# Another order of the splits, copies and silus in the fast feed-forward's pair loop

## The chip, the cores and the metric

The kernel runs on one NeuronCore of a Trainium2 chip: TensorE (matmuls), VectorE, ScalarE, GpSimd and SyncE, which here issues the DMAs of the weights. The metric is device time in microseconds, here of one core. Fp32 operands are multiplied as pairs of fp32r parts, high and low.

## The reference, cut to what matters

Two blocks of two layers, 512 tokens, width 1024. The changed code is the feed-forward, which stands six times in the program: twice in the first block (`swiglu`, behind a layer norm) and four times in the second (behind an RMS norm).

```python
D_FF = D_FF_2 = 2816
def swiglu(x, w13, w2):
    a, b = jnp.split(x @ w13, 2, axis=-1)
    return (jax.nn.silu(a) * b) @ w2
def swiglu_2(x, w_gate, w_up, w_down):
    return (jax.nn.silu(x @ w_gate) * (x @ w_up)) @ w_down
# first block:  x = layer_norm(ALPHA * x + swiglu(x, w13, w2))
# second block: h = h + 0.5 * swiglu_2(rmsnorm(h, g), w_gate, w_up, w_down)
```

## The kernel before

Activations lie transposed, [feature, token], in eight tiles of 128 x 512. A product in full precision is three matmuls: high x high, low x high, high x low. Each weight tile comes from HBM into one of four slots `w_raw`; ScalarE casts it to its high part, VectorE subtracts that to get the low part.

Class `Seven` forms the gate and up projections by a Strassen-like scheme with seven half-size products in place of eight. One n is a pair of 128-row output tiles of gate (n even) or of up (n odd). Its seven products are named A11, A12, A22 (weight blocks as they are) and S1 to S4 (sums of blocks); each is 4 x 3 matmuls of 256 columns (`pe_product`, L902 to L908; its matmuls are L905 to L907). For each product ScalarE makes `part_high` (`act_part`, L999) and VectorE `part_low` (`dve_part`, L1101); VectorE also forms the weight sums S1 to S4 (`dve_sum`, L1121). The results are four quarters of gate or up, named 11, 22, 21 and 12:

- a bank Y gathers A11, then S2, then S3, then A22. ScalarE copies it out after A11 (copy 1), after S2 (copy 2) and after S3 (copy 3) (`act_copy`, L1010). TensorE can't run A22 of n before copy 3 of n, S2 before copy 1, or S3 before copy 2.
- VectorE's joins (`dve_join`, L1136) add a copy and a bank: 11, 22 and 12. Quarter 21 is read from bank Y.
- for gate (n even), in stages behind an RMS norm VectorE multiplies each quarter by rstd (`dve_scale`, L1150), then ScalarE takes its silu (`act_silu`, L1026). In the two stages behind a layer norm there is no scale.
- for up (n odd), VectorE multiplies a quarter by the gated one (`dve_multiply`, L1162). When a tile t of hidden (0 or 1) is whole, ScalarE casts its high part (`act_hidden`, L1031) and VectorE subtracts (`dve_hidden`, L1168).

A stage has three phases f; their n are 0 to 5, 6 to 13 and 14 to 19 (two tiles of n<0 are done classically at the start of the stage). A phase is the pair loop and then the down projection of its hidden tiles (L191 to L193). The order on each engine is written out by hand: `pe_pairs` (TensorE: in iteration n A11, A12 of n, A22 of n-1, S2 of n, S4 of n-1, S1, S3 of n), `act_pairs` and `dve_pairs`. The engines keep in step by counting semaphores; each engine runs its queue in order, so that whatever stands behind a waiting instruction waits too. SyncE refills a slot of `w_raw` once the parts of it are split (`sync_pairs`): the tile of n+2 follows A22's low part of n.

At the start of an RMS stage (`rms_ffn_stage`) four classical weight groups c = 0 to 3 run on TensorE, while ScalarE and VectorE form the sums of activations (`t_a` to `t_d`, T sums) that the seven products read. `act_high(2, 2)` and `dve_low(2, 2)` are the split of weight group 2.

Of the kernel before, what the change touches and what calls it, by code (L numbers as in the profile page):

```python
# [738 lines left out]
class Seven:  # L739
# [296 lines left out]
    def act_pairs(self, act, S, f, opening=None):  # L1036
        a, b = self.first[f], self.last[f]
        c = self.classic + DT * f
        for n in range(a, b + 1):
            up = n % 2  # L1040
            self.act_copy(act, S, 1, n)
            if n == 0 and opening:
                opening()
            if up and n - 2 >= a:
                self.act_hidden(act, S, f, n - 2, 0)
            if n < b:
                self.act_part(act, S, "A11", n + 1)
            else:
                self.act_high(act, S, c, self.down_at[f])
            if n == a:  # L1050
                self.act_copy(act, S, 2, n)
            if n > a and up:
                self.act_silu(act, S, "22", n - 1)
            if n < b:
                self.act_part(act, S, "A12", n + 1)
            self.act_part(act, S, "A22", n)
            if n > a:
                self.act_copy(act, S, 2, n)
            if n < b:
                self.act_part(act, S, "S2", n + 1)  # L1060
            else:
                self.act_high(act, S, c + 1, self.down_at[f] + 1)
            if n > a:
                if up:
                    self.act_silu(act, S, "21", n - 1)
                else:
                    self.act_hidden(act, S, f, n - 1, 1)
            if not up:
                self.act_silu(act, S, "11", n)
            self.act_part(act, S, "S4", n)  # L1070
            if n > a and up:
                self.act_silu(act, S, "12", n - 1)
            if n < b:
                self.act_part(act, S, "S1", n + 1)
                self.act_copy(act, S, 3, n)
                self.act_part(act, S, "S3", n + 1)
# [109 lines left out]
    def dve_pairs(self, dve, S, f, opening=None):  # L1186
        a, b = self.first[f], self.last[f]
        c = self.classic + DT * f
        for n in range(a, b + 1):
# [6 lines left out]
            if n > a:  # L1196
                self.dve_part(dve, S, "S3", n)
                self.dve_join(dve, S, "22", n - 1)
            if up and n - 2 >= a:
                self.dve_hidden(dve, S, f, self.group(n - 2), 0)  # L1200
            if n < b:
                self.dve_part(dve, S, "A11", n + 1)
            else:
                self.dve_low(dve, S, c, self.down_at[f])
            if n > a:
                if up:
                    self.dve_scale(dve, S, "22", n - 1)
                else:
                    self.dve_multiply(dve, S, "22", n - 1)
            if n < b:  # L1210
                self.dve_part(dve, S, "A12", n + 1)
            self.dve_join(dve, S, "11", n)
            self.dve_part(dve, S, "A22", n)
            if not up:
                self.dve_scale(dve, S, "11", n)
            if n > a:
# [11 lines left out]
            if n > a and not up:  # L1228
                self.dve_hidden(dve, S, f, self.group(n - 1), 1)
# [5 lines left out]
            if n > a:  # L1235
                if up:
                    self.dve_scale(dve, S, "12", n - 1)
                else:
                    self.dve_multiply(dve, S, "12", n - 1)
            if n < b:  # L1240
                self.dve_part(dve, S, "S1", n + 1)
        self.dve_join(dve, S, "22", b)
# [186 lines left out]
def rms_ffn_stage(nc, C, scale, gain, split=False, summed=None, after=None, p_dram=None):  # L1429
# [8 lines left out]
    with ExitStack() as ctx:  # L1438
# [12 lines left out]
        with stage(nc, Seven.SEMS + " x_high x_low x_scaled row_sums table_in logged rstd_in gate_gated out_scaled "  # L1451
# [37 lines left out]
            def _(act):  # L1489
# [11 lines left out]
                for q in range(4):  # L1501
# [3 lines left out]
                    if q == (2 if split else 1):  # L1505
                        V.act_high(act, S, 2, 2)
# [4 lines left out]

                act.wait_ge(S.t_sums, 1)
# [38 lines left out]
            def _(dve):  # L1551
# [20 lines left out]
                V.dve_low(dve, S, 2, 2)  # L1572
# [3 lines left out]
                for q in range(4):  # L1576
                    nc.vector.scalar_tensor_tensor(t_c[:, q, :], C.h[:, 4 + q, late], gain(4 + q), t_c[:, q, :],
                                                   ALU.mult, ALU.subtract).then_inc(S.t_sums, 1)
                gate(0)
# [2649 lines left out]
```

## Time and profile before

| | |
|---|---|
| time, median of 3 runs | 3605.2 us (3603.13 to 3606.12) |
| profiled execution | 3603.13 us, its span 3601.3 us |
| busy: VectorE, ScalarE, GpSimd | 2507.5 (70%), 1667.0 (46%), 191.7 (5%) |
| TensorE weight loads | 2913.2 (81%) |
| granted TensorE clock, mean | 0.994 |

How to read it: busy is the time in which an engine has an instruction in hand. A wait row gives who waited, for whose result, us in total, times and the longest. In the timeline a row is one instruction or a few alike, with its start from the beginning of the span; in square brackets stands how long the engine was idle ahead of it and who ended that. An instruction can begin a little before the one ahead of it ends, so the distance of starts is what it costs its queue.

### The profile page before, as it was taken

How to read it: one execution, taken by the hardware profiler on the slowest of the kernel's cores; microseconds unless marked ns; L12 is line 12 of the kernel's file. 1: busy time of each engine (PE TensorE's matmuls, PEld its weight loads, DVE VectorE, ACT ScalarE, POOL GpSimd, SP SyncE). 2: the span in 40 equal slices, each digit the busy share in tenths (PEclk: the TensorE clock that was granted, in tenths of full speed). 3: DMA queues.
4: the chain of work that ended last, by engine and by line, in shares of the span. 5: the costliest groups of instructions: out<-in, count | busy, mean ns of one | idle time of the engine just before them, and what ended most of it. 6: DMA issues, size and time to landing. Idle time of an engine off the chain costs nothing. (4 is left out here: it accounts for less than half of the span.)

```text
span 3601.3 us, 53818 instructions
## 1 busy us (share of the span) xinstructions
PE 3424.6 (95%) x20064; PEld 2913.2 (81%) x20088; DVE 2507.5 (70%) x4235; ACT 1667.0 (46%) x3012; POOL 191.7 (5%) x162
## 2 busy tenths in 40 slices
PE   9999999999999998999999999999999999999998
PEld 7787789977778996898876689887898886688885
DVE  3386867766686677687576778676786666787775
ACT  4343534445463446353444544355443434553354
POOL 0001000010200000000100000002000001000002
PEclk9999999999999999999999999999999999999999
DMA  4201233222123332232320233322233220232222
GB/s 146 87 1 36 83 96 104 90 87 65 48 81 97 101 94 69 94 100 89 97 65 14 76 100 95 94 85 85 94 94 98 91 84 18 60 99 89 94 87 77
DMA packets 85072, 293.78 MB, mean 82 GB/s; under 512 B 9424, under 2 KB 12240, under 8 KB 84560
## 3 DMA queue, kind: packets, MB, share of 16 engines
q1 hardware_dynamic: 84240, 289.31, 25.3%
q8 instruction: 162, 2.65, 0.3%
q10 hardware_dynamic: 576, 1.05, 0.1%
q14 instruction: 94, 0.77, 0.1%
HBM read 288.22 MB, written 2.10 MB: 81 GB/s over the span
## 5 line engine op out<-in xcount | busy, mean ns | idle before, releaser
L905 PE MATMUL bank<-x_high,part_high 128*128 128x256 f32 x1920 | 551.5, 287 | 59.0 <-ACT sq_sum_and_last L1010 33.6
L907 PE MATMUL bank<-x_high,part_low 128*128 128x256 f32 x1920 | 543.8, 283 | 0.0
L906 PE MATMUL bank<-x_low,part_high 128*128 128x256 f32 x1920 | 543.8, 283 | 0.0
L191 PE MATMUL bank<-hidden_high,w_high 128*128 128x512 f32 x1056 | 416.0, 394 | 33.0 <-DVE w_low L1095 33.0
L905 PEld LDWEIGHTS bank<-x_high,part_high 128*128 128x128 f32 x1920 | 368.3, 192 | 73.0 <-ACT sq_sum_and_last L1010 39.9
L192 PE MATMUL bank<-hidden_low,w_high 128*128 128x512 f32 x1056 | 414.1, 392 | 0.0
L193 PE MATMUL bank<-hidden_high,w_low 128*128 128x512 f32 x1056 | 413.3, 391 | 0.0
L905 PE MATMUL bank<-t_high,part_high 128*128 128x256 f32 x1440 | 409.6, 284 | 0.0
L906 PE MATMUL bank<-t_low,part_high 128*128 128x256 f32 x1440 | 408.0, 283 | 0.0
L907 PE MATMUL bank<-t_high,part_low 128*128 128x256 f32 x1440 | 407.7, 283 | 0.0
L191 PE MATMUL bank<-x_high,w_high 128*128 128x512 f32 x936 | 372.8, 398 | 20.7 <-DVE w_low L157 7.2
L157 DVE TENSOR_TENSOR w_low<-w_raw,w_high 128x1024 fp32r<-128x1024 f32 (+3 forms) x155 | 181.9, 1173 | 301.6 <-ACT w_high L152 301.6
L1101 DVE TENSOR_TENSOR part_low<-w_raw,part_high 128x512 fp32r<-128x512 f32 x480 | 326.1, 685 | 65.0 <-ACT part_high L999 64.0
L906 PEld LDWEIGHTS bank<-x_low,part_high 128*128 128x128 f32 x1920 | 368.7, 192 | 1.2
L907 PEld LDWEIGHTS bank<-x_high,part_low 128*128 128x128 f32 x1920 | 368.6, 192 | 0.0
L192 PE MATMUL bank<-x_low,w_high 128*128 128x512 f32 x936 | 365.1, 390 | 0.0
L193 PE MATMUL bank<-x_high,w_low 128*128 128x512 f32 x936 | 364.9, 390 | 0.0
L989 ACT CAST w_high<-w_raw 128x1024 fp32r<-128x1024 f32 (+2 forms) x166 | 161.1, 977 | 368.8 <-PE bank L193 365.2
L999 ACT CAST part_high<-w_raw 128x512 fp32r<-128x512 f32 x480 | 283.4, 616 | 23.6 <-PE bank L907 23.4
L905 PEld LDWEIGHTS bank<-t_high,part_high 128*128 128x128 f32 x1440 | 276.9, 192 | 2.8 <-ACT sq_sum_and_last L1010 2.7
L906 PEld LDWEIGHTS bank<-t_low,part_high 128*128 128x128 f32 x1440 | 276.9, 192 | 0.0
L907 PEld LDWEIGHTS bank<-t_high,part_low 128*128 128x128 f32 x1440 | 276.9, 192 | 0.0
(620 smaller groups left out, 6671.1 us busy)
## 6 DMA issues: line engine op xcount, KB each, us to landing
w_raw<-in_stream SPq DMA_DIRECT2D x477, 512.0 KB, 3.5
w_raw<-in_stream SPq DMA_DIRECT2D x64, 384.0 KB, 3.2
w_raw<-in_stream SPq DMA_DIRECT2D x4, 576.0 KB, 3.6
dft_positions<-in_dft SPq DMA_DIRECT2D x2, 1024.0 KB, 4.8
w_raw<-in_stream SPq DMA_DIRECT2D x16, 128.0 KB, 2.1
out<-result SPq DMA_DIRECT2D x4, 512.0 KB, 2.7
h<-in_x ACTq DMA_DIRECT2D x4, 256.0 KB, 6.3
h<-in_x SPq DMA_DIRECT2D x4, 256.0 KB, 6.9
```

The source lines that it names most:

```text
L157: self.nc.vector.tensor_tensor(self.lo[:, j % 2, 0:size], self.raw[:, j % RAW_SLOTS, 0:size], self.hi[:, j % 2, 0:size].bitcast(F32), ALU. ...
L191: nc.tensor.matmul(out, lhs[0], rhs[0], start=start, stop=False)
L192: nc.tensor.matmul(out, lhs[0], rhs[1], start=False, stop=False)
L193: return nc.tensor.matmul(out, lhs[1], rhs[0], start=False, stop=stop)
L905: nc.tensor.matmul(out, self.hi[:, s, at], x[0], start=start and q == 0, stop=False, skip_group_check=True)
L906: nc.tensor.matmul(out, self.hi[:, s, at], x[1], start=False, stop=False, skip_group_check=True)
L907: mm = nc.tensor.matmul(out, self.lo[:, s, at], x[0], start=False, stop=stop and q == 3, skip_group_check=True)
L989: self.nc.scalar.copy(W.hi[:, self.slot(c), 0:W.sizes[g]], W.raw[:, g % RAW_SLOTS, 0:W.sizes[g]]).then_inc(S.high_ready, 1)
L999: self.nc.scalar.copy(self.shaped(kind, self.hi[:, self.SLOT[kind], :]), self.source(kind, n)).then_inc(S.part_high, 1)
L1101: self.nc.vector.tensor_tensor(self.shaped(kind, self.lo[:, s, :]), self.source(kind, n), self.shaped(kind, self.hi[:, s, :]).bitcast(F32) ...
```

## The change

No instruction is added or dropped; some change places in `act_pairs`, `dve_pairs` and the start of `rms_ffn_stage`. "up" is n odd. The core of the diff:

```diff
@@ act_pairs
         for n in range(a, b + 1):
             up = n % 2
+            if n > a:
+                self.act_copy(act, S, 3, n - 1)
             self.act_copy(act, S, 1, n)
             ...
-            if up and n - 2 >= a:
-                self.act_hidden(act, S, f, n - 2, 0)
             ...
             if n < b:
                 self.act_part(act, S, "A12", n + 1)
+            if not up:
+                self.act_silu(act, S, "11", n)
             self.act_part(act, S, "A22", n)
             if n > a:
+                if up:
+                    self.act_silu(act, S, "21", n - 1)
+                else:
+                    self.act_hidden(act, S, f, n - 1, 1)
                 self.act_copy(act, S, 2, n)
             ...
-            if n > a:
-                if up:
-                    self.act_silu(act, S, "21", n - 1)
-                else:
-                    self.act_hidden(act, S, f, n - 1, 1)
-            if not up:
-                self.act_silu(act, S, "11", n)
             self.act_part(act, S, "S4", n)
             ...
             if n < b:
                 self.act_part(act, S, "S1", n + 1)
-                self.act_copy(act, S, 3, n)
+            if n > a and not up:
+                self.act_hidden(act, S, f, n - 1, 0)
+            if n < b:
                 self.act_part(act, S, "S3", n + 1)
@@ dve_pairs
             if n > a:
-                self.dve_part(dve, S, "S3", n)
                 self.dve_join(dve, S, "22", n - 1)
-            if up and n - 2 >= a:
-                self.dve_hidden(dve, S, f, self.group(n - 2), 0)
             if n < b:
                 self.dve_part(dve, S, "A11", n + 1)
-            else:
-                self.dve_low(dve, S, c, self.down_at[f])
-            if n > a:
-                if up:
-                    self.dve_scale(dve, S, "22", n - 1)
-                else:
-                    self.dve_multiply(dve, S, "22", n - 1)
+            if n > a and up:
+                self.dve_scale(dve, S, "22", n - 1)
             if n < b:
                 self.dve_part(dve, S, "A12", n + 1)
+            if n > a and not up:
+                self.dve_multiply(dve, S, "22", n - 1)
             self.dve_join(dve, S, "11", n)
-            self.dve_part(dve, S, "A22", n)
+            if n == b:
+                self.dve_low(dve, S, c, self.down_at[f])
             if not up:
                 self.dve_scale(dve, S, "11", n)
+            self.dve_part(dve, S, "A22", n)
             ...
-            if n > a and not up:
-                self.dve_hidden(dve, S, f, self.group(n - 1), 1)
             self.dve_part(dve, S, "S4", n)
             ...
             if n < b:
                 self.dve_part(dve, S, "S1", n + 1)
+            if n > a and not up:
+                self.dve_multiply(dve, S, "12", n - 1)
+                self.dve_hidden(dve, S, f, self.group(n - 1), 1)
+            if n < b:
+                self.dve_part(dve, S, "S3", n + 1)
+            if n > a and not up:
+                self.dve_hidden(dve, S, f, self.group(n - 1), 0)
@@ rms_ffn_stage, ScalarE: act_high(2, 2) from between the scalings of x to
   behind all eight; VectorE: dve_low(2, 2) from ahead of the first T sum to
   behind the four L1577
```

What the order of the built programs shows, in an RMS stage. ScalarE, an even iteration in the middle of a phase, before, from copy 1 on: `part_high` is a cast of `act_part` (from `part_sums`: S1, S2, S3; from `w_raw`: the A and S4), L1010 a copy, L1026 a silu, L1031 the cast of hidden.

```order
L1010 COPY sq_sum_and_last<-bank 128x256
L999 CAST part_high<-w_raw 128x512 x3
L1010 COPY sq_sum_and_last<-bank 128x256
L999 CAST part_high<-part_sums 128x512
L1031 CAST hidden_high<-hidden_and_gated 128x512
L1026 ACTIVATE hidden_and_gated<-hidden_and_gated 128x256
L999 CAST part_high<-w_raw 128x512
L999 CAST part_high<-part_sums 128x512
L1010 COPY sq_sum_and_last<-bank 128x256
L999 CAST part_high<-part_sums 128x512
```

The same stretch now, from copies 3 and 1:

```order
L1010 COPY sq_sum_and_last<-bank 128x256 x2
L999 CAST part_high<-w_raw 128x512 x2
L1026 ACTIVATE hidden_and_gated<-hidden_and_gated 128x256
L999 CAST part_high<-w_raw 128x512
L1031 CAST hidden_high<-hidden_and_gated 128x512
L1010 COPY sq_sum_and_last<-bank 128x256
L999 CAST part_high<-part_sums 128x512
L999 CAST part_high<-w_raw 128x512
L999 CAST part_high<-part_sums 128x512
L1031 CAST hidden_high<-hidden_and_gated 128x512
L999 CAST part_high<-part_sums 128x512
L1010 COPY sq_sum_and_last<-bank 128x256 x2
```

The silu went ahead of the third cast (A22), the first cast of hidden ahead of copy 2 and the cast of S2, the second one ahead of the cast of S3, and copy 3 behind that cast.

VectorE, the middle of an even iteration, before: `part_low` is a subtract of `dve_part`, L1136 a join, L1150 a scale, L1162 a multiply.

```order
L1162 TENSOR_TENSOR hidden_and_gated<-hidden_and_gated 128x256
L1101 TENSOR_TENSOR part_low<-w_raw,part_high 128x512
L1136 TENSOR_TENSOR hidden_and_gated<-sq_sum_and_last,bank 128x256
L1101 TENSOR_TENSOR part_low<-w_raw,part_high 128x512
L1150 TENSOR_TENSOR hidden_and_gated<-hidden_and_gated,rstd 128x256
L1162 TENSOR_TENSOR hidden_and_gated<-bank,hidden_and_gated 128x256
```

And now (the file is a line longer here, so that L1137 is the join):

```order
L1102 TENSOR_TENSOR part_low<-w_raw,part_high 128x512 x2
L1163 TENSOR_TENSOR hidden_and_gated<-hidden_and_gated 128x256
L1137 TENSOR_TENSOR hidden_and_gated<-sq_sum_and_last,bank 128x256
L1151 TENSOR_TENSOR hidden_and_gated<-hidden_and_gated,rstd 128x256
L1102 TENSOR_TENSOR part_low<-w_raw,part_high 128x512
L1163 TENSOR_TENSOR hidden_and_gated<-bank,hidden_and_gated 128x256
```

The scale went ahead of A22's subtract and stands directly behind its join.

VectorE, the end of an even iteration and the beginning of the odd one, before (L1121 with `part_sums<-w_raw` and `part_sums<-part_sums,w_raw` are the sums S1 and S2 that begin an iteration, L1168 the subtract of hidden):

```order
L1136 TENSOR_TENSOR hidden_and_gated<-sq_sum_and_last,bank 128x256
L1121 TENSOR_TENSOR w_raw<-w_raw,part_sums 128x2x256
L1162 TENSOR_TENSOR hidden_and_gated<-hidden_and_gated 128x256
L1101 TENSOR_TENSOR part_low<-part_sums,part_high 128x512
L1121 TENSOR_TENSOR part_sums<-w_raw 128x512
L1121 TENSOR_TENSOR part_sums<-part_sums,w_raw 128x512
L1101 TENSOR_TENSOR part_low<-part_sums,part_high 128x512
L1136 TENSOR_TENSOR hidden_and_gated<-sq_sum_and_last,bank 128x256
L1168 TENSOR_TENSOR hidden_low<-hidden_and_gated,hidden_high 128x512
```

And now:

```order
L1137 TENSOR_TENSOR hidden_and_gated<-sq_sum_and_last,bank 128x256
L1122 TENSOR_TENSOR w_raw<-w_raw,part_sums 128x2x256
L1102 TENSOR_TENSOR part_low<-part_sums,part_high 128x512
L1163 TENSOR_TENSOR hidden_and_gated<-hidden_and_gated 128x256
L1169 TENSOR_TENSOR hidden_low<-hidden_and_gated,hidden_high 128x512
L1102 TENSOR_TENSOR part_low<-part_sums,part_high 128x512
L1169 TENSOR_TENSOR hidden_low<-hidden_and_gated,hidden_high 128x512
L1122 TENSOR_TENSOR part_sums<-w_raw 128x512
L1122 TENSOR_TENSOR part_sums<-part_sums,w_raw 128x512
L1137 TENSOR_TENSOR hidden_and_gated<-sq_sum_and_last,bank 128x256
```

Both subtracts of hidden and the subtract of S3 went to the end of the even iteration, ahead of the next sums.

## Rows read from the trace of the kernel before

**Rows 1.** The page, busy time: us, share of the span, instructions.

```profile
PE 3424.6 (95%) x20064; PEld 2913.2 (81%) x20088; DVE 2507.5 (70%) x4235; ACT 1667.0 (46%) x3012; POOL 191.7 (5%) x162
```

**Rows 2.** Waits of TensorE, whole span: for whom, us, times, longest.

```profile
PE bank L905 <- ACT sq_sum_and_last L1010: 33.6, 31, 1.3
...
PE bank L905 <- DVE hidden_and_gated L1136: 11.6, 14, 2.7
```

**Rows 3.** Windows of an RMS and a layer-norm phase; TensorE's wait in the first.

```profile
2182.50:2273.00 90.50, 86.55 (x692) 84.61 (x691) 75.36 (x144) 46.34 (x100) 0.00 (x0) 1.00 0.32 100
1140.50:1225.70 85.20, 85.09 (x692) 84.16 (x691) 69.91 (x127) 47.47 (x100) 0.00 (x0) 1.00 0.34 106
...
PE bank L905 <- ACT sq_sum_and_last L1010: 3.6, 3, 1.3
```

**Rows 4.** All waits of VectorE in two pairs of iterations, 2204.9 to 2248.8.

```profile
DVE part_low L1101 <- ACT part_high L999: 4.0, 4, 1.0
```

**Rows 5.** Timeline of VectorE in the RMS phase: start, duration, instruction, idle before.

```profile
2226.88 0.69 DVE L1121 TENSOR_TENSOR part_sums<-w_raw 128x512 f32<-128x512 f32 x1
2227.70 0.69 DVE L1121 TENSOR_TENSOR part_sums<-part_sums,w_raw 128x512 f32<-128x512 f32 x1
2228.32 0.68 DVE L1101 TENSOR_TENSOR part_low<-part_sums,part_high 128x512 fp32r<-128x512 f32 x1
2228.92 0.41 DVE L1136 TENSOR_TENSOR hidden_and_gated<-sq_sum_and_last,bank 128x256 f32<-128x256 f32 x1
2229.25 0.68 DVE L1101 TENSOR_TENSOR part_low<-w_raw,part_high 128x512 fp32r<-128x512 f32 x1
...
2232.06 0.41 DVE L1162 TENSOR_TENSOR hidden_and_gated<-bank,hidden_and_gated 128x256 f32<-128x256 f32 x1
...
2236.78 0.69 DVE L1121 TENSOR_TENSOR part_sums<-w_raw 128x512 f32<-128x512 f32 x1
...
2240.35 0.42 DVE L1150 TENSOR_TENSOR hidden_and_gated<-hidden_and_gated,rstd 128x256 f32<-128x256 f32 x1
2241.76 0.69 DVE L1101 TENSOR_TENSOR part_low<-w_raw,part_high 128x512 fp32r<-128x512 f32 x1 [0.99 <-ACT part_high L999]
...
2248.84 0.69 DVE L1121 TENSOR_TENSOR part_sums<-w_raw 128x512 f32<-128x512 f32 x1
```

**Rows 6.** Timeline of ScalarE in the same pair of iterations.

```profile
2229.61 0.37 ACT L1010 COPY sq_sum_and_last<-bank 128x256 f32<-128x256 f32 x1 [0.82 <-PE bank L907]
2229.88 0.62 ACT L999 CAST part_high<-part_sums 128x512 fp32r<-128x512 f32 x1
2232.51 0.62 ACT L1031 CAST hidden_high<-hidden_and_gated 128x512 fp32r<-128x512 f32 x1 [2.00 <-DVE hidden_and_gated L1162]
...
2240.80 0.42 ACT L1026 ACTIVATE hidden_and_gated<-hidden_and_gated 128x256 f32<-128x256 f32 x1 [3.48 <-DVE hidden_and_gated L1150]
2241.13 1.12 ACT L999 CAST part_high<-w_raw 128x512 fp32r<-128x512 f32 x2
```

**Rows 7.** Timeline of TensorE: A22 of n=9; last S3, RMS; last S3, layer norm.

```profile
2226.44 0.38 PE L905 MATMUL bank<-x_high,part_high 128*128 128x256 f32 x1 [1.25 <-ACT sq_sum_and_last L1010]
...
2264.41 0.28 PE L905 MATMUL bank<-t_high,part_high 128*128 128x256 f32 x1
...
1217.16 0.28 PE L905 MATMUL bank<-t_high,part_high 128*128 128x256 f32 x1
```

**Rows 8.** Timeline of VectorE, iterations 6 and 7: A22's subtract, next S1 sum.

```profile
2188.86 0.69 DVE L1101 TENSOR_TENSOR part_low<-w_raw,part_high 128x512 fp32r<-128x512 f32 x1
...
2193.46 0.69 DVE L1121 TENSOR_TENSOR part_sums<-w_raw 128x512 f32<-128x512 f32 x1 [0.44 <-DMA w_raw<-in_stream]
```

**Rows 9.** Timeline at the start of an RMS stage: VectorE, then TensorE's first part.

```profile
2054.38 1.23 DVE L1574 TENSOR_TENSOR w_raw<-sq_sum_and_last,part_sums 128x1024 f32<-128x1024 f32 x1 [0.39 <-ACT sq_sum_and_last L1503]
...
2058.96 1.22 DVE L1095 TENSOR_TENSOR w_low<-w_raw,w_high 128x1024 fp32r<-128x1024 f32 x1
...
2068.57 0.36 PE L905 MATMUL bank<-x_high,part_high 128*128 128x256 f32 x1 [1.31 <-DVE part_low L1101]
```

More of the change, by code:

```diff
@@ L1234, in dve_pairs @@
                 self.dve_sum(dve, S, "S4", n + 1)
[L1235 to L1239, printed above, removed]
+            if n > a and up:
+                self.dve_scale(dve, S, "12", n - 1)
             if n < b:
                 self.dve_part(dve, S, "S1", n + 1)
+            if n > a and not up:
[5 more added lines that the diff above has]
+                self.dve_hidden(dve, S, f, self.group(n - 1), 0)
         self.dve_join(dve, S, "22", b)
@@ L1504, in _ @@
                                              scale=gain(q)).then_inc(S.x_scaled, 1)
-                    if q == (2 if split else 1):
-                        V.act_high(act, S, 2, 2)
                 def gate(t):
@@ L1510, in gate @@
                     nc.scalar.activation(gated[:, t, :], gated[:, t, :], ACT.Silu).then_inc(S.gate_gated, 1)
+                V.act_high(act, S, 2, 2)
                 act.wait_ge(S.t_sums, 1)
@@ L1570, in gate @@
                                             ALU.mult).then_inc(S.gate_ready, 1)
-                V.dve_low(dve, S, 2, 2)
                 dve.wait_ge(S.x_scaled, 8)
@@ L1578, in _ @@
                                                    ALU.mult, ALU.subtract).then_inc(S.t_sums, 1)
+                V.dve_low(dve, S, 2, 2)
                 gate(0)
```

## The prediction, written before the changed kernel ran

> **What bounds the kernel now.** I began with the page's busy times: TensorE is busy 95% of the span [rows 1], so a change in ScalarE's and VectorE's order can act only through TensorE's idle time. The waits, filtered to TensorE, are next: the largest inside the pair loop is 33.6 us for ScalarE's copy out of a bank (L1010) [rows 2]. The windows view of one phase of each kind of stage says where: the RMS phase lasts 90.5 us with VectorE busy 75.4, the layer-norm phase 85.2 us with 69.9 [rows 3], both of the same eight n and 56 products. Only the first has the copy's wait, three times, 3.6 us [rows 3].
>
> That wait names ScalarE. The timeline of VectorE in the RMS phase says something else. From one S1 sum (iteration n=10) to the same sum two iterations on, 2226.88 to 2248.84, are 21.96 us [rows 5], and within two such pairs VectorE waited four times, always for ScalarE's cast L999, 0.99 us at a time [rows 4, 5]; never for TensorE. And what does that cast wait for? VectorE's own multiplication L1150: ScalarE stood 3.48 us for it, then ran the silu, then the cast [rows 6]. So VectorE waits for its own result to come back through ScalarE. In these stages the pair of iterations is a closed loop of VectorE and ScalarE of 21.96 us, while TensorE needs 14 products x 12 matmuls x 0.12 us = 20.16 us (0.12 us is the distance between starts in its timeline; the 85.2 us window of 56 products bears it out, with 4 us of down-projection in it). TensorE's 1.25 us before A22 [rows 7] is where the surplus shows. In layer-norm stages the loop is shorter (no scaling by rstd) and TensorE sets 20.16.
>
> **The change, part by part.** Step sizes from rows 5: a 512-wide VectorE operation costs 0.60 us start to start, a 256-wide one 0.33, and one that needs the result of the one straight ahead about 0.2 more (2226.88 to 2227.70 is 0.82). ScalarE: a cast 0.5 start to start, 0.62 until its result is there, a copy 0.27, a silu 0.33 [rows 6]; a handover between the two 0.03 to 0.05. The hop "scale, silu, cast, subtract" took 1.41 us (2240.35 to 2241.76), of which VectorE's own step is 0.33: 1.08 us lost.
>
> No work is added or removed. What is new is which VectorE result stands ahead of which cast. Even iteration of an RMS stage, 9.90 us before (2226.88 to 2236.78 [rows 5]):
> - silu 11 now stands ahead of cast A22, and its scale ahead of VectorE's A22: a new hop, +1.08; scale directly behind its join, +0.20.
> - the cast of hidden (L1031, t=1) now stands ahead of copy 2 and cast S2. From multiply 21: 0.45 to ScalarE's start (2232.06 to 2232.51 [rows 5, 6]) + 0.52 + 0.27 + 0.62 + 0.03 = 1.89, where VectorE has 0.94 of work: +0.95.
> - the cast of hidden (t=0) now stands ahead of cast S3, itself behind multiply 12: 0.45 + 0.52 + 0.62 + 0.03 = 1.62 against 0.94: +0.68.
> - the subtract of hidden t=0 comes over from the odd iteration: +0.60. The S1 sum no longer stands directly behind the S1 part: -0.1.
> Sum 13.3. Odd iteration, 12.06 before: -0.60, -0.1, and silu 21 now ahead of copy 2 and cast S2: 0.46 + 0.33 + 0.27 + 0.62 + 0.03 = 1.71 against 1.27: +0.44. Sum 11.8. The two old hops of 1.08 stay. New pair: 25.1 us, +3.15, and TensorE waits 4.9 us in it. Copy 3 gets ahead of copy 1 and only one cast lies between it and its product, but this buys nothing, as its silu is late with VectorE.
>
> Layer-norm stages: no scales (-1.33), the silus 22 and 12 hang on joins with a 0.60 subtract or sum beneath (-0.6 each), silu 21 reads the bank (-0.44), the dependent step goes (-0.2). 25.1 - 3.2 = 21.9 a pair: over TensorE's 20.16, +1.8. The slack that hid VectorE there (before: about 19.0 by the same steps) is gone.
>
> One whole phase, n=6 to 13, RMS. In iteration 6 the new hop ends part A22 1.6 us later than 2188.86 [rows 8]; its buffer's refill releases the S1 sum of n=8 (the DMA wait before 2193.46 [rows 8], 3.9 us after A22's end): 12.6 us from the start of the phase. Odd iteration 7: 24.4. Two pairs: 74.7. In iteration 12, copy 3 stands behind the cast of S3, 12.4 us into the iteration: TensorE's A22 at 87.1, its last S3 four products (5.76) later at 92.8. Before it began 81.9 us in (2264.41 [rows 7]): +10.9. Phases of six n have one pair less: +7.7 each. The first phase opens with the classical group, and I take the same for it. Per RMS stage 26.3, four of them: 105 us. Layer norm, the same walk: 11.8, 21.0, 65.0, A22 at 76.9, last S3 at 82.6, where it was 76.7 (1217.16 [rows 7], from 1140.5): +5.9, the short phases +4.1; two stages: 28 us.
>
> The rest of a phase keeps its order: six tiles of the down projection cover the last copies (4.1 us), and VectorE has reached them. The two weight splits for the down projection move within the last iteration and are done 4 us before use.
>
> Start of an RMS stage: cast and subtract of split 2 go behind the T sums. VectorE's T sums began when ScalarE's scaling was done (2054.38 [rows 9]); they now start 0.9 earlier (twice the 0.5 of a half as wide cast), and then carry the subtract (1.22 us, about 1.13 start to start [rows 9]): +0.2. TensorE stalls 1.3 to 2.7 us at its third weight group, but behind it it waited anyway until 2068.57 for the first part [rows 9], and 0.2 late is all that is left. Ends: -0.9 (the earlier T sums alone) to +2.7 (the stall alone) a stage; I take 0.2, as the chain of VectorE ends last there. Four times: 1 us.
>
> The Trainium skill's page VectorE: DVE Perf Modes (The DRAIN you can't avoid) says that a semaphore between chained operations costs nothing extra. Rows 5 show 0.82 against 0.60 for a sum that waits for the sum ahead of it, so the row decides; by the rule the RMS pair would be 0.2 shorter, some 6 us over the kernel.
>
> Sum: 105 + 28 + 1 = 134 us on the profiled execution's 3603.1 (span 3601.3 and 1.8 around it), which is within 2.1 of the median 3605.2: 3738 us.
>
> **Rivals.** (a) Faster. The wait for copy 3 is what it says: ScalarE's order. Then taking the silu and hidden casts out from between removes the 33.6 us [rows 2] and nothing else moves: 3570. For it: TensorE's waits name nothing bigger in the loop, and VectorE is busy only 83% of the phase [rows 3]. Against: VectorE's idle 17% is its own hop; rows 4 have no wait of it for TensorE. Decides if VectorE's loop gets under 20.16. Chance 0.05. The Trainium skill's page Perfetto Trace Analysis (Identifying the Most-Contended Engine) takes the engine with the highest occupancy as the bottleneck; by that rule VectorE's order is free while TensorE is at 95% [rows 1] and this rival holds. Rows 4 and 5 speak against it: the less busy engine's loop is the longer one.
> (b) No change: the new hops fall into time in which VectorE would be idle and the A22 wait moves to another product. That needs all four new hops hidden; they are additive in an in-order queue. 0.03.
> (c) Slower by less: the casts ahead of copy 2 are hidden and only the silu hop at A22 counts: +1.2 a pair in RMS stages, none in layer norm, which has 1.1 spare: (4 + 3 + 3) pairs x 4 stages x 1.2 = 48, 3651. 0.12.
> (d) Slower by more: TensorE's stalls of 1.7 to 1.9 us, twice a pair, bring its clock to the lower level (1.2 GHz) for stretches. Half speed costs at most what TensorE has spare, 4.9 us in RMS but none in layer-norm stages and down projections; one lost microsecond a pair: 60 pairs, 3800. 0.10.
> The forecast itself: 0.70.
>
> **How the numbers follow.** Likeliest 3738. Its own range, with each new hop 20% off and the first phase unlike the others, is 3705 to 3765. Range for 8 in 10: the lower end reaches most of the way to (c), 3680; the upper towards (d), 3770. 0.2% is 7 us, about what can be told from no change. Faster 0.05 (a), same 0.03 (b), slower 0.92.
>
> **What would show it.** In the new profile: the S1 sums of an RMS phase 25.1 us apart every second iteration, those of layer norm 21.9; VectorE waiting for ScalarE's casts before parts A22, S2 and S3 of even iterations (1.1, 0.95, 0.7), with no wait for TensorE; TensorE idle before S3, A22 and S3 again, some 4.9 us a pair; the RMS phase of eight n 101 us long, the layer-norm one 91. I am wrong if the sums stand 20.2 apart (a), or if the casts of hidden run without VectorE waiting behind them (c).

## The result, and the profile after

The changed kernel takes 3738.1 us, the median of 4 runs (3735.7 to 3740.55), the kernel before 3605.7 beside it (4 runs): ratio 1.0363, interval 1.0344 to 1.0382. It is slower by 132 us; the forecast was 3738, and how much of that agreement is luck stands further down. The page of its profiled execution (3737.3 us of span) answers to [rows 1], and the waits of TensorE and of VectorE over the whole span to [rows 2]:

```profile
PE 3455.2 (92%) x20064; PEld 2918.8 (78%) x20088; DVE 2518.7 (67%) x4235; ACT 1658.2 (44%) x3012; POOL 191.9 (5%) x162
```

```profile
PE bank L905 <- ACT sq_sum_and_last L1010: 133.4, 145, 1.6
...
PE bank L905 <- DVE hidden_and_gated L1137: 17.3, 18, 2.2
```

```profile
DVE part_low L1102 <- ACT part_high L999: 221.5, 271, 2.2
```

The instruction counts are those of before. TensorE's wait for ScalarE's copies has grown from 33.6 to 133.4 us, in 145 places instead of 31; VectorE's wait for ScalarE's casts (L999) over the whole span has grown from 99.6 to 221.5 us. Read alone, TensorE's line blames the copies; what holds them stands on VectorE. Its timeline over two iterations of the same RMS phase, n=8 and n=9, answers to [rows 5] (lines of VectorE are one higher than before: L1102 is the subtract, L1137 a join, L1151 a scale, L1163 a multiply, L1169 the subtract of hidden):

```profile
2273.07 0.69 DVE L1122 TENSOR_TENSOR part_sums<-w_raw 128x512 f32<-128x512 f32 x1
2273.89 0.69 DVE L1122 TENSOR_TENSOR part_sums<-part_sums,w_raw 128x512 f32<-128x512 f32 x1
...
2276.37 0.41 DVE L1137 TENSOR_TENSOR hidden_and_gated<-sq_sum_and_last,bank 128x256 f32<-128x256 f32 x1
2276.81 0.42 DVE L1151 TENSOR_TENSOR hidden_and_gated<-hidden_and_gated,rstd 128x256 f32<-128x256 f32 x1
2278.23 0.69 DVE L1102 TENSOR_TENSOR part_low<-w_raw,part_high 128x512 fp32r<-128x512 f32 x1 [0.99 <-ACT part_high L999]
2278.84 0.42 DVE L1163 TENSOR_TENSOR hidden_and_gated<-bank,hidden_and_gated 128x256 f32<-128x256 f32 x1
2279.17 0.68 DVE L1122 TENSOR_TENSOR part_sums<-w_raw 128x512 f32<-128x512 f32 x1
2280.73 0.69 DVE L1102 TENSOR_TENSOR part_low<-part_sums,part_high 128x512 fp32r<-128x512 f32 x1 [0.88 <-ACT part_high L999]
...
2285.10 0.69 DVE L1102 TENSOR_TENSOR part_low<-part_sums,part_high 128x512 fp32r<-128x512 f32 x1 [0.60 <-ACT part_high L999]
...
2286.32 0.68 DVE L1122 TENSOR_TENSOR part_sums<-w_raw 128x512 f32<-128x512 f32 x1
...
2290.09 0.69 DVE L1102 TENSOR_TENSOR part_low<-w_raw,part_high 128x512 fp32r<-128x512 f32 x1 [0.99 <-ACT part_high L999]
...
2293.31 0.69 DVE L1102 TENSOR_TENSOR part_low<-part_sums,part_high 128x512 fp32r<-128x512 f32 x1 [0.33 <-ACT part_high L999]
...
2296.87 1.29 DVE L1102 TENSOR_TENSOR part_low<-part_sums,part_high 128x512 fp32r<-128x512 f32 x2 [0.99 <-ACT part_high L999]
2298.08 0.68 DVE L1122 TENSOR_TENSOR part_sums<-w_raw 128x512 f32<-128x512 f32 x1
```

From S1 sum to S1 sum are now 25.01 us, 13.25 for the even and 11.76 for the odd iteration (21.96 before). VectorE waits six times for a cast: the two old waits of 0.99 (2290.09, 2296.87) and four new ones, 0.99 behind scale 11, 0.88 behind multiply 21, 0.60 behind multiply 12, 0.33 in the odd iteration. ScalarE's timeline shows its side of the second and third:

```profile
2279.29 0.62 ACT L1031 CAST hidden_high<-hidden_and_gated 128x512 fp32r<-128x512 f32 x1 [1.09 <-DVE hidden_and_gated L1163]
2279.82 0.37 ACT L1010 COPY sq_sum_and_last<-bank 128x256 f32<-128x256 f32 x1
2280.08 0.62 ACT L999 CAST part_high<-part_sums 128x512 fp32r<-128x512 f32 x1
...
2283.93 0.62 ACT L1031 CAST hidden_high<-hidden_and_gated 128x512 fp32r<-128x512 f32 x1 [2.19 <-DVE hidden_and_gated L1163]
2284.46 0.61 ACT L999 CAST part_high<-part_sums 128x512 fp32r<-128x512 f32 x1
```

The cast of hidden waits for the multiply at 2278.84, then copy 2, then the cast of S2, whose end at 2280.70 frees VectorE's subtract at 2280.73: 1.89 us from multiply to subtract, as worked out. TensorE's part, the same two iterations, its four waits in them (S3, A22, S3, A22):

```profile
2280.23 0.39 PE L905 MATMUL bank<-t_high,part_high 128*128 128x256 f32 x1 [1.56 <-ACT sq_sum_and_last L1010]
2285.39 0.38 PE L905 MATMUL bank<-x_high,part_high 128*128 128x256 f32 x1 [0.59 <-ACT sq_sum_and_last L1010]
2292.81 0.39 PE L905 MATMUL bank<-t_high,part_high 128*128 128x256 f32 x1 [1.41 <-ACT sq_sum_and_last L1010]
2297.68 0.39 PE L905 MATMUL bank<-x_high,part_high 128*128 128x256 f32 x1 [0.30 <-ACT sq_sum_and_last L1010]
```

The windows of the two kinds of phase, an RMS one and a layer-norm one, answer to [rows 3] (us, busy time of PE, PEld, DVE, ACT and POOL, clock, DMA share, GB/s):

```profile
2249.00:2349.80 100.80, 88.39 (x692) 84.80 (x691) 76.42 (x144) 45.99 (x100) 0.00 (x0) 1.00 0.28 90
1163.90:1255.10 91.20, 86.59 (x692) 84.44 (x691) 69.61 (x127) 46.02 (x100) 0.00 (x0) 1.00 0.31 99
```

90.5 has become 100.8, 85.2 has become 91.2, and the granted clock is 1.00 in both. The four waits of TensorE add up to 1.56 + 0.59 + 1.41 + 0.30 = 3.86 us a pair.

### The profile page after: what moved, and what is told of

Read it like the earlier page. It is cut to its first block and busy times, and to the rows that moved or that the text cites. A ratio compares the mean times of both kernels' runs of the same rounds, so it can differ in the third digit from the quotient of the medians.

```text
span 3737.3 us, 53818 instructions
## 1 busy us (share of the span) xinstructions
PE 3455.2 (92%) x20064; PEld 2918.8 (78%) x20088; DVE 2518.7 (67%) x4235; ACT 1658.2 (44%) x3012; POOL 191.9 (5%) x162
## 5 line engine op out<-in xcount | busy, mean ns | idle before, releaser
L1102 DVE TENSOR_TENSOR part_low<-w_raw,part_high 128x512 fp32r<-128x512 f32 x480 | 323.9, 686 | 116.7 <-ACT part_high L999 116.7
L1026 ACT ACTIVATE hidden_and_gated<-hidden_and_gated 128x256 f32<-128x256 f32 x220 | 91.9, 418 | 497.1 <-DVE hidden_and_gated L1151 372.1
L1102 DVE TENSOR_TENSOR part_low<-part_sums,part_high 128x512 fp32r<-128x512 f32 x360 | 241.1, 687 | 104.9 <-ACT part_high L999 104.8
L999 ACT CAST part_high<-w_raw 128x512 fp32r<-128x512 f32 x480 | 287.1, 618 | 1.7 <-PE bank L907 1.2
```

Of the source, the lines that this page charges most:

```text
L999: self.nc.scalar.copy(self.shaped(kind, self.hi[:, self.SLOT[kind], :]), self.source(kind, n)).then_inc(S.part_high, 1)
L1026: self.nc.scalar.activation(self.gated[:, t, c], src, ACT.Silu).then_inc(S.quarter_gated, 1)
L1102: self.nc.vector.tensor_tensor(self.shaped(kind, self.lo[:, s, :]), self.source(kind, n), self.shaped(kind, self.hi[:, s, :]).bitcast(F32) ...
```

## The experiments

In each the comparison is with the kernel before, run on the same chip.

**One hop taken back at a time.** A hop is here one result of VectorE that goes through ScalarE before VectorE can go on. Four kernels, each the changed one with one new hop undone, two executions each. `e1_no_silu11`:

```diff
             if n < b:
                 self.act_part(act, S, "A12", n + 1)
-            if not up:
-                self.act_silu(act, S, "11", n)
             self.act_part(act, S, "A22", n)
...
+            if not up:
+                self.act_silu(act, S, "11", n)
             self.act_part(act, S, "S4", n)
```

> The changed kernel with silu 11 put back behind the cast of S2 on ScalarE; all else as changed. Theory (each new hop costs VectorE's in-order loop its own length): the wait of 1.0 us before part A22 of even n goes, 0.25 comes back at S4; RMS pair 24.2 us (25.0 in the changed kernel), layer-norm pair 21.1 (21.95), about ten even iterations a stage in six stages: 50 us less, 3688. Rival (the hops overlap, one of them sets the pair): the pair stays 25.0 and the time 3738.

`e2_no_hidden1` and `e4_no_silu21` put one call behind copy 2 and the cast of S2 again, as before:

```diff
             if n > a:
-                if up:
-                    self.act_silu(act, S, "21", n - 1)        # back in e4
-                else:
-                    self.act_hidden(act, S, f, n - 1, 1)      # back in e2
                 self.act_copy(act, S, 2, n)
```

> The changed kernel with the cast of hidden t=1 put back behind copy 2 and the cast of S2. Theory: the wait of 0.9 us before part S2 of even iterations goes; RMS pair 24.1, layer-norm pair 21.0; seven such iterations a stage: 40 us less, 3698. Rival (overlap): 3738.

> The changed kernel with silu 21 back behind copy 2 and the cast of S2. Theory: the wait of 0.33 us before part S2 in odd iterations of RMS stages goes; RMS pair 24.6, layer-norm pair 21.95 as it was; 12 us less, 3726. Rival (overlap): 3738.

`e3_no_hidden0` puts the cast and the subtract of hidden t=0 back into the odd iteration:

```diff
-            if n > a and not up:
-                self.act_hidden(act, S, f, n - 1, 0)
...
+            if up and n - 2 >= a:
+                self.act_hidden(act, S, f, n - 2, 0)    # behind copy 1; dve_hidden behind join 22
```

> The changed kernel with cast and subtract of hidden t=0 back in the odd iteration. Theory: the wait of 0.6 us before part S3 goes, and in layer-norm stages the subtract also fills the wait for silu 22 (0.5); RMS pair 24.3, layer-norm pair 20.8; 19 + 16 us less, 3703. Rival (overlap): 3738.

Measured (the pair is the distance of S1 sums in each trace):

| | time, us | ratio (interval) | pair RMS | pair layer norm |
|---|---|---|---|---|
| changed kernel | 3738.1 | 1.0363 (1.0344 to 1.0382) | 25.01 | 21.95 |
| silu 11 back | 3684.4 | 1.0217 (1.0187 to 1.0247) | 24.15 | 21.1 |
| hidden t=1 back | 3696.1 | 1.0249 (1.0220 to 1.0279) | 24.14 | 21.1 |
| hidden t=0 back | 3703.0 | 1.0269 (1.0239 to 1.0298) | 24.31 | 20.75 |
| silu 21 back | 3725.4 | 1.0331 (1.0301 to 1.0361) | 24.60 | 21.96 |

Each came within 4 us of its expectation. All four hops carry cost, and silu 21 only in RMS stages, where it hangs on a scale. The four savings don't simply add: in time they come to 144 us, where all four together gave 118 (below). In RMS stages they are 2.84 of the 3.05 us by which the pair had grown; in layer-norm stages they are 2.90 us, though the pair stands only 1.79 above TensorE's 20.16.

**One hop alone.** `e7_silu11_only` is the kernel before with scale 11 and silu 11 moved ahead of A22's subtract and cast.

```diff
+            if not up:
+                self.act_silu(act, S, "11", n)
             self.act_part(act, S, "A22", n)
...
+            if not up:
+                self.dve_scale(dve, S, "11", n)
             self.dve_part(dve, S, "A22", n)
-            if not up:
-                self.dve_scale(dve, S, "11", n)
```

> The kernel before with scale 11 and silu 11 alone moved ahead of A22's subtract and cast. Theory: RMS pair 21.96 + 1.28 = 23.2, layer-norm pair 19.0 + 1.1 = 20.1, still under TensorE's 20.16 and so unchanged; 40 iterations x 1.28, 3650 to 3656. Rival (TensorE's products set the pair and cover the hop): 3605.

Measured: 3657.1 us (two executions), 1.0139 (1.0119 to 1.0159), a microsecond over the range. The pair is what the hop says, 2232.53 to 2255.71 or 23.18 us, and VectorE has a third kind of 0.99 us wait in it, at A22's subtract:

```profile
2232.53 0.69 DVE L1121 TENSOR_TENSOR part_sums<-w_raw 128x512 f32<-128x512 f32 x1
...
2238.30 0.69 DVE L1101 TENSOR_TENSOR part_low<-w_raw,part_high 128x512 fp32r<-128x512 f32 x1 [0.99 <-ACT part_high L999]
...
2248.63 0.69 DVE L1101 TENSOR_TENSOR part_low<-w_raw,part_high 128x512 fp32r<-128x512 f32 x1 [0.99 <-ACT part_high L999]
...
2254.98 0.69 DVE L1101 TENSOR_TENSOR part_low<-part_sums,part_high 128x512 fp32r<-128x512 f32 x1 [0.99 <-ACT part_high L999]
2255.71 0.69 DVE L1121 TENSOR_TENSOR part_sums<-w_raw 128x512 f32<-128x512 f32 x1
```

The layer-norm pair went to 20.03 us on VectorE, under TensorE's 20.16 as expected; yet the layer-norm phases, counted as free, were 8.5 us longer in sum over the six (443.9 against 435.4): rival (c)'s "none in layer norm" was too low.

**The copy alone.** `e6_copy3` is the kernel before with copy 3 behind the cast of S3.

```diff
-                self.act_copy(act, S, 3, n)
                 self.act_part(act, S, "S3", n + 1)
+                self.act_copy(act, S, 3, n)
```

> The kernel before with copy 3 put behind the cast of S3, nothing else. Theory: TensorE's wait before A22 grows by the cast's 0.5 us, but the RMS pair is VectorE's loop and stays 21.96; its other spare time shrinks: 3605 to 3607. Rival (the wait for copy 3 sets the pair, as the wait table reads): 28 waits x 0.5 = 14 us more, 3619, pair 22.5.

Measured: 3611.8 us, 1.0015 (1.0004 to 1.0027). The pair stays, 21.98 us, so the loop doesn't run through the copy. But it isn't free, and the time is above the 3605 to 3607 of the theory: TensorE's wait for L1010 is 47.8 us instead of 33.6, and the twelve RMS phases took 921.7 us instead of 915.9.

**All four hops back.** `e5_no_new_hop` undoes the four above; there remain copy 3 behind the cast of S3, the earlier subtract of S3, scale 11 ahead of A22's subtract, the subtract of hidden t=1 behind multiply 12, multiply 22 behind the subtract of A12, the first down weight's subtract behind join 11, and the start of the stage.

> The changed kernel with all four put back (silu 11, silu 21, both casts of hidden and the subtract of t=0); what stays is copy 3 behind the cast of S3, the subtract of S3 ahead of the sums, scale 11 ahead of A22's subtract and the start of the RMS stages. Theory: the pair is 21.9 us in RMS stages and 20.16 in layer-norm stages again, 3606 us, level with the kernel before. Rival (what stays costs by itself): 3615 or more.

A miss: 3620.0 us, 1.0032 (1.0021 to 1.0044), 14 above 3606 and 12 above the kernel before as run beside it. The hops carry nine tenths of the loss (118 of 132 us), not all. Two things stand in its trace, whose RMS pair is 22.26 us. VectorE waits once more in each even iteration, before the subtract of S4; and TensorE's stall at A22 has grown from 1.25 [rows 7] to 1.79 us, with a clock of 0.98 in the two RMS phases shown here, one of six n and one of eight. In order: VectorE, ScalarE, TensorE, two windows.

```profile
2233.81 0.42 DVE L1163 TENSOR_TENSOR hidden_and_gated<-bank,hidden_and_gated 128x256 f32<-128x256 f32 x1
...
2235.74 0.69 DVE L1102 TENSOR_TENSOR part_low<-w_raw,part_high 128x512 fp32r<-128x512 f32 x1 [0.32 <-ACT part_high L999]
```

```profile
2234.26 0.62 ACT L1031 CAST hidden_high<-hidden_and_gated 128x512 fp32r<-128x512 f32 x1
2234.79 0.41 ACT L1026 ACTIVATE hidden_and_gated<-hidden_and_gated 128x256 f32<-128x256 f32 x1
2235.11 0.60 ACT L999 CAST part_high<-w_raw 128x512 fp32r<-128x512 f32 x1
```

```profile
2361.57 0.38 PE L905 MATMUL bank<-x_high,part_high 128*128 128x256 f32 x1 [1.79 <-ACT sq_sum_and_last L1010]
```

```profile
2317.10:2386.20 69.10, 65.62 (x518) 64.51 (x517) 55.64 (x106) 34.76 (x74) 0.00 (x0) 0.98 0.29 89
2184.20:2275.50 91.30, 87.49 (x692) 85.91 (x692) 75.47 (x144) 46.94 (x100) 0.00 (x0) 0.98 0.31 99
```

From multiply 21 (2233.81) run the cast of hidden, silu 11 and the cast of S4, 1.93 us in all; since the subtract of hidden t=1 had left, VectorE had only 1.2 us of work and its own 0.42 beneath. Two kernels told the two apart. `e9_hidden_low_back` puts that subtract back:

```diff
+            if n > a and not up:
+                self.dve_hidden(dve, S, f, self.group(n - 1), 1)
             self.dve_part(dve, S, "S4", n)
...
                 self.dve_multiply(dve, S, "12", n - 1)
-                self.dve_hidden(dve, S, f, self.group(n - 1), 1)
```

> The kernel with all four new hops taken out (3620.0 us), and VectorE's subtract of hidden t=1 back in its old place, ahead of the subtract of S4. In that kernel's trace VectorE waits 0.32 us before the subtract of S4 in every even iteration: from multiply 21 (2233.81) ScalarE's cast of hidden, silu 11 and cast S4 take 1.93 us, and VectorE has two 0.60 steps less beneath than before, since the subtract of hidden went behind multiply 12. Theory A (this wait is the excess over 3606): pair of an RMS stage 22.26 - 0.32 = 21.94 us, 10 pairs in 4 stages, 12.8 us less: 3607 us, at most 3612 with what copy 3 alone cost (5.7). Rival B (the excess is copy 3's late place, with TensorE's longer stalls and the stretches of lower clock behind them): 3616 to 3620.

`e10_copy3_back` puts copy 3 back ahead of the cast of S3, and leaves the wait:

```diff
-            if n > a:
-                self.act_copy(act, S, 3, n - 1)
             self.act_copy(act, S, 1, n)
...
                 self.act_part(act, S, "S1", n + 1)
+                self.act_copy(act, S, 3, n)
                 self.act_part(act, S, "S3", n + 1)
```

> The kernel with all four new hops taken out (3620.0 us), and copy 3 back ahead of cast S3. Theory A (the excess is VectorE's 0.32 us wait before the subtract of S4): the pair stays 22.26, and only the 5.7 us come back that copy 3 behind cast S3 cost when it was moved alone: 3614 to 3618. Rival B (copy 3 and the clock are the whole excess): 3604 to 3608, and about 10 stretches of lower clock in place of 18.

Measured: 3605.3 us, 0.9993 (0.9984 to 1.0002), and 3609.0 us, 1.0009 (1.0000 to 1.0018), 12 runs each. The same two windows, of `e9_hidden_low_back` and then of `e10_copy3_back`:

```profile
2319.00:2386.20 67.20, 64.12 (x518) 63.02 (x517) 55.28 (x106) 34.56 (x74) 0.00 (x0) 1.00 0.29 91
2185.50:2275.80 90.30, 85.84 (x692) 84.35 (x691) 75.21 (x144) 46.83 (x100) 0.00 (x0) 1.00 0.31 100
```

```profile
2316.20:2383.60 67.40, 64.86 (x518) 63.19 (x517) 55.44 (x106) 34.11 (x74) 0.00 (x0) 1.00 0.28 91
2183.50:2274.70 91.20, 87.29 (x692) 84.77 (x691) 75.71 (x144) 46.49 (x100) 0.00 (x0) 1.00 0.31 99
```

Neither theory is the whole. With the wait gone the pair is 21.85 and the excess is gone (A's number). With the wait left the pair is 22.44, not the 22.26 that A took, and yet most of the excess is gone too (B's number, nearly). The 0.18 more in that pair are a second small wait: copy 3 now stands between the casts of S1 and S3 (2204.72 on ScalarE), and VectorE's two subtracts of S1 and S3 take 1.48 us, where they take 1.29 in `e5_no_new_hop`:

```profile
2204.85 1.48 DVE L1100 TENSOR_TENSOR part_low<-part_sums,part_high 128x512 fp32r<-128x512 f32 x2 [0.99 <-ACT part_high L999]
```

Over the twelve RMS phases: 915.9 us before, 931.3 with both, 916.4 without the wait, 921.0 without the late copy. So without the late copy the longer pair costs about 5 us, and about 10 more come only where the wait and the late copy meet and the stall at A22 reaches 1.79 us. The late copy without the wait is 0.5 us here and 5.8 in `e6_copy3`; part of that difference is the pair, 21.85 here and 21.98 there, and the rest is not explained.

**The start alone.** `e11_start_only` is the kernel before with the changed `rms_ffn_stage`.

```diff
-                    if q == (2 if split else 1):
-                        V.act_high(act, S, 2, 2)
...
+                V.act_high(act, S, 2, 2)
...
-                V.dve_low(dve, S, 2, 2)
...
+                V.dve_low(dve, S, 2, 2)    # behind the T sums
```

> The kernel before with the start of the RMS stages alone as changed: cast and subtract of weight group 2 behind the scalings and the T sums. Theory (VectorE's chain ends last there, TensorE waits for the first part anyway): +0.2 us a stage, 3604 to 3609 us. Rival (TensorE's stall at weight group 2 adds in full, 1.3 to 2.7 us a stage): 3611 to 3617.

Measured: 3607.5 us, 1.0003 (0.9993 to 1.0013): the theory. In its trace the stage begins 0.11 us earlier than in that of the kernel before (its first matmul starts at 2045.11 instead of 2045.22). Counted from there, the T sums start 0.96 us earlier than in [rows 9], carry the subtract, and the first parts' subtract comes 0.19 us late (2067.82, where it was 2067.74). TensorE's stall at the third weight group is there, and costs nothing (VectorE's timeline, then TensorE's):

```profile
2053.31 1.22 DVE L1572 TENSOR_TENSOR w_raw<-sq_sum_and_last,part_sums 128x1024 f32<-128x1024 f32 x1 [6.01 <-ACT sq_sum_and_last L1503]
...
2067.82 1.29 DVE L1101 TENSOR_TENSOR part_low<-w_raw,part_high 128x512 fp32r<-128x512 f32 x2
```

```profile
2057.44 0.50 PE L191 MATMUL bank<-x_high,w_high 128*128 128x512 f32 x1 [1.17 <-DVE w_low L1095]
```

**The other direction.** If hops set the pair, the two old ones can go. `e8_no_old_hop` is the kernel before with two silus moved behind the casts that they held up:

```diff
-            if n > a and up:
-                self.act_silu(act, S, "22", n - 1)
             if n < b:
                 self.act_part(act, S, "A12", n + 1)
             self.act_part(act, S, "A22", n)
+            if n > a and up:
+                self.act_silu(act, S, "22", n - 1)
...
-            if n > a and up:
-                self.act_silu(act, S, "12", n - 1)
             if n < b:
                 self.act_part(act, S, "S1", n + 1)
+            if n > a and up:
+                self.act_silu(act, S, "12", n - 1)
```

> The kernel before with its own two hops taken out: silu 22 behind the casts of A12 and A22, silu 12 behind the cast of S1. Theory: VectorE's loop drops by 2 x 1.08 to 19.8 us, under TensorE's 20.16; the RMS pair is 20.16, TensorE's waits for copy 3 are gone (about 36 us), 3568. Rival (silu and copy on ScalarE are what is short, and order only moves the wait): 3595 to 3605.

Measured: 3560.0 us, 0.9875 (0.9858 to 0.9891): faster than both kernels, by 8 us more than expected. The RMS phases are 45 us shorter in sum. From the S1 sum to the same sum of the next pair are 19.81 us:

```profile
2207.08 0.69 DVE L1122 TENSOR_TENSOR part_sums<-w_raw 128x512 f32<-128x512 f32 x1
...
2226.89 0.69 DVE L1122 TENSOR_TENSOR part_sums<-w_raw 128x512 f32<-128x512 f32 x1
```

VectorE has no wait left in the two pairs up to 2226.9, TensorE none for a copy in the whole phase; the phase lasts 85.4 us, like a layer-norm one.

**What the freed path then meets.** With the loop out of the way, TensorE's largest wait is in the down projection, for the subtract of the third tile's weight. `e12_no_old_hop_down` adds a change of order on TensorE: two products of the second down tile wait until the first tile is finished.

```diff
-        for q in range(tiles - 2):
+        held = tiles - 4
+        for q in range(held):
             self.pe_down_tile(pe, S, f, 1, q, q == 0, False)
...
         self.pe_down_tile(pe, S, f, 0, tiles - 2, False, True)
+        for q in range(held, tiles - 2):
+            self.pe_down_tile(pe, S, f, 1, q, False, False)
+        self.pe_down_tile(pe, S, f, 1, tiles - 1, False, False)
         self.pe_down_tile(pe, S, f, 1, tiles - 2, False, True)
```

> The kernel without the two old hops (silu 22 behind cast A22, silu 12 behind cast S1; 3560.0 us), and on TensorE two products of the second down tile held back until the first down tile is finished. TensorE waited there in each of the 18 phases 1.7 to 1.97 us for the last subtract of hidden's splits and the second down weight. Theory: the two held products (6 matmuls of 0.24 us, 1.44 us) start later than the wait that they stand behind, so that 1.44 us of each of the 18 waits are filled where the wait is one for the products of hidden, and none where it is for the down weight itself. In the trace the wait stands at the first product of the second down tile, for w_low (the subtract of its weight), so the first down tile's two last products must be able to run ahead of it; in this kernel they still stand behind it in the queue. By this reading: no gain, 3555 to 3565. Rival (the kernel was built on the reading that the wait is at the last two products of the first tile): 3530 to 3536.

The theory was wrong and the rival right in direction, though the gain is larger than its 3530 to 3536: 3525.5 us, 0.9773 (0.9759 to 0.9787), the fastest kernel here. Both had put the wait at the first or second tile. In `e8_no_old_hop` it stands at the first product of the third (the waits over the span, TensorE's timeline, ScalarE's):

```profile
PE bank L191 <- DVE w_low L1096: 35.1, 23, 2.0
```

```profile
2261.30 0.50 PE L191 MATMUL bank<-hidden_high,w_high 128*128 128x512 f32 x1 [1.97 <-DVE w_low L1096]
```

```profile
2258.75 1.99 ACT L989 CAST w_high<-w_raw 128x1024 fp32r<-128x1024 f32 x2 [4.24 <-PE bank L193]
```

ScalarE's cast for the third tile waits for TensorE to finish the first (2258.75), and only one product of 0.68 us was queued behind that. Now four are (two products and the one with the last hidden tile are held back), 2.04 us more, just above the 1.97 of the stall. No wait of TensorE for that subtract is left among the ten largest, and 34.5 us are gone.

## Why the prediction was right or wrong

- **What bounds the kernel** (VectorE's and ScalarE's closed loop, not the copy that TensorE's wait names): shown. Putting hops in lengthens the pair (e7), taking the two old ones out shortens it to 19.81 (e8), moving the copy leaves it (e6). The Trainium skill (Perfetto Trace Analysis, Identifying the Most-Contended Engine) takes the engine with the highest occupancy as the most contended and says to optimize it first. Here that is TensorE (matmuls 95%, weight loads 81% [rows 1]), and e8 gained some 46 us by moving two calls on ScalarE, the engine at 46%.
- **Even iteration, 13.3 us**: 13.25. **Odd, 11.8**: 11.76. **TensorE's wait in it, 4.9**: the pair is 4.85 longer than 20.16, but the four waits in its timeline are 3.86, and one of them, 0.30 before A22 of the odd iteration, was not in the list. The rest is in no wait row: a matmul lasts 0.28 us where the distance of starts is 0.12, so that 0.16 of each stall lie under the last matmul ahead of it, and behind the stall the second matmul starts 0.23 after the first instead of 0.12 (2285.39 to 2285.62). Four times 0.27 are about the missing microsecond. The single hops, tried apart: silu 11 with its scale 1.22 a pair alone (1.28 predicted; 0.86 when taken out of the full change, where the scale stays early); taken out, silu 21 0.41 (0.44); hidden t=1 0.87 (0.95) and t=0 0.70 (0.68).
- **Layer-norm pair, 21.9**: 21.95.
- **Phases.** Over the twelve RMS phases 1018.3 us against 915.9, +102.4 (105 predicted); the phases of eight n were 10.3 to 10.8 longer, not 10.9, the short ones 7.2 to 7.8 (7.7). The six layer-norm phases 463.6 against 435.4, +28.2 (28).
- **Start, 1 us in four stages**: +0.6 of 3606.8 when tried alone (e11), with the mechanism as told: 0.19 us late where 0.2 was taken.
- **What was missing.** The phases and the start come to some 131 us; the two spans differ by 136.0. Of the 5 left, 3.8 lie ahead of the first pair loop, which TensorE reached at 409.8 us before and at 413.6 after. No instruction there has moved; the clock differs: up to there the trace has 6.8 us at half clock before and 17.1 after. The last microsecond stays open. The windows up to that point, before and after:

```profile
0.00:409.80 409.80, 391.11 (x2038) 308.38 (x2043) 238.95 (x472) 172.42 (x292) 19.66 (x18) 0.99 0.20 67
```

```profile
0.00:413.60 413.60, 396.08 (x2038) 311.74 (x2043) 239.14 (x472) 172.56 (x292) 19.68 (x18) 0.98 0.20 66
```

  There was no term for such scatter; the repeats hold it (3735.7 to 3740.6). So the phases and the start came 3 us under the sum, and the profiled execution lost 3.8 ahead of them to the clock: the agreement with 3738 to a tenth of a microsecond is luck. The agreement to a few microseconds is not; it comes pair by pair and phase by phase from the steps named.
- **The step that failed** is the edits costed at nothing. "This buys nothing" of copy 3 holds for the loop, but the copy's late place cost 3.8 to 6 us when moved alone (e6: 3.8 by the medians, 5.8 in the RMS phases); and for the subtract of hidden t=1, moved behind multiply 12, I named no cover at all. Its old place covered the chain to the cast of S4. In the full change the cast of hidden and silu 11 no longer stand between the casts of S2 and S4, VectorE has no wait before the subtract of S4 (2281.34, right behind the one of S2 at 2280.73), and the cover isn't needed, so the total didn't show it. With the hops undone it is worth 0.4 us a pair (22.26 against 21.85, of which 0.32 are the wait), and with the late copy some 15 us (e5, e9).
- **Rivals.** (a), that the silus and casts between are harmless, is refuted by e1 to e4, and (b), that all four are hidden, by the time itself. (c), only the hop at A22, is 3657 of 3738 (e7): it is the largest of the four, not the only one. (d), the clock: the stalls reach 1.6 us, not 1.7 to 1.9. Ahead of one at the very end, behind the last matmul, the changed kernel has 11 stretches at half clock against 10 before, 44.4 and 34.1 us in sum. None of the changed kernel's lies in an RMS phase, and all the 10.3 us that it has more lie ahead of the first pair loop; at half clock they are at most 5 us of the loss.
- The sentence of the Trainium skill that the prediction cites, that a semaphore after each of a chain of VectorE operations costs nothing extra (VectorE: DVE Perf Modes, The DRAIN you can't avoid), is not borne out for these sums: the one that waits for the one ahead starts 0.82 us after it (2273.07 to 2273.89), an independent operation of that size 0.60.

## What to carry to other kernels

Where two engines pass results to and fro in hand-written order, follow each wait back through both queues until it comes to the engine you started from; the length of that loop, not the busy share, says what an edit costs. In this kernel each operation that waited for the other engine, placed ahead of one which that engine waits for, cost 0.4 to 1.2 us a pair; try it behind them first. And work that covers a chain is worth its cover: before moving it, name the chain, even if today something else is later.

## What the runs showed of the hardware

The granted clock fell to its lower level (0.50, that is 1.2 GHz) in `e5_no_new_hop` behind a stall of 1.79 us at A22 (2361.57 above); the window from 2362.8 on (clock 0.51, 18 matmuls in 3.4 us), and the one ahead of it:

```profile
2362.80:2366.20 3.40, 3.40 (x18) 3.40 (x18) 3.37 (x8) 0.69 (x3) 0.00 (x0) 0.51 0.02 5
2353.00:2362.80 9.80, 8.01 (x67) 7.80 (x66) 7.68 (x17) 6.16 (x14) 0.00 (x0) 1.00 0.31 94
```

In each of that kernel's four phases of n=14 to 19 in RMS stages such a stretch begins within 1.3 us of the A22 that ended a stall of 1.78 or 1.79 us, and the phase is 2 us longer than before. Over the program there are 18 such stretches ahead of the last one; with stalls of up to 1.60 us 13 (`e9_hidden_low_back`) and 12 (`e6_copy3`), with up to 1.27 us 9 (`e10_copy3_back`), in the kernel before 10. Counted inside the twelve RMS phases alone, where those stalls are, the difference is plainer: 9 in `e5_no_new_hop`, 2 before and in `e6_copy3`, 1 each in `e9_hidden_low_back` and `e10_copy3_back`, and none in the changed kernel, though it has stalls of 1.4 to 1.6 us in nearly every iteration there. All 9 of `e5_no_new_hop` begin within 1.6 us of the end of a stall of 1.78 or 1.79 us; it has 13 such stalls, counting one of 1.77. So the stretches came behind stalls of 1.78 us, and not behind more frequent ones of 1.6; what decides between the two, and why not each of the 13, stays open. It matters for small differences: an edit that moved the loop by 0.4 us a pair (e9 to e5) cost 15 us, some 10 of them in the phases with these stretches.
